# An earlier request for four weight units, idle products in the routing, and an earlier first product

### What does this kernel compute?

```python
def hierarchical_moe(h, ...):
    xt = rms_norm(h, norm_g).reshape(B * S, D)
    g_prob = softmax(xt @ w_group + b_group)            # 4 groups, the best is taken
    g_idx, g_w = argmax(g_prob), its probability
    e_logits = (xt @ w_router + b_router)[group g_idx]  # 8 experts in it
    top_p, top_i = top_k(softmax(e_logits), 2)
    gates = one_hot(expert ids) * g_w * top_p / sum(top_p)
    for each expert e:                                   # w_gate_up[e] 1024 x 1024, w_down[e] 512 x 1024
        a, b = split(xt @ w_gate_up[e])
        y += (silu(a) * b) @ w_down[e] * gates[:, e]

h = x
h = h + conformer_conv_module(h)     # rms_norm, pw1 (1024 -> 2048), a * sigmoid(gate),
                                     # 31-tap depthwise conv, layer_norm, silu, pw2 (1024 -> 1024)
h = h + hierarchical_moe(h, layer 0)
k, v = shared_mla_kv(h)
h = h + mla_attention_layer(h, k, v) # ends with the output product o @ w_o
h = h + hierarchical_moe(h, layer 1)
```

### Which lines change?

The two slots that hold `w_o` come last in layer 1's order of slots, so that units 4 to 7 take the zone's four slots; they wait for the fourth count of `o_done` (the heads' products of the second tile) and no longer for `wo_done`, which units 8 and 9 wait for. Four products of `ident` with the router's weights, whose result nobody reads, are added to each layer's routing: three ahead of the wait for the mask, one behind the position products. The depthwise rows have a semaphore and a group of transposes of their own, behind the transposes of `xn`; products m = 0 and 1 of `pw1` follow that group and do not wait for the copy `dwT`, which the later ones do. The normed input no longer waits for the copy of the parameter columns. A sigmoid of one column is added on ScalarE behind the first two norms. In layer 0 the transposes of the last tile come before the logits of the first. The two products of the expert counts, the arithmetic of the number of rounds and its four register loads come later.

```diff
         wr = sb("wr", [P, L, KD, NR])
+        wr_flat = wr[:, :, :, :].rearrange("p l k r -> p (l k r)")
         br = sb("br", [P, L, NR])
...
         EARLY = UNITS * (QUADS - 1)
-        slot_order = ((9, 0, 1, 2, 3, 6, 8, 4, 5, 7), (5, 4, 3, 2, 0, 1, 6, 7, 8, 9))
+        slot_order = ((9, 0, 1, 2, 3, 6, 8, 4, 5, 7), (5, 4, 3, 2, 6, 7, 8, 9, 0, 1))
         turn_last = [(EARLY % SLOTS + (u - 2)) % SLOTS for u in range(UNITS)]
...
         pos_in = sem("pos_in")
+        dw_in, dw_ready = sem("dw_in"), sem("dw_ready")
         rows_in, late_in, small_in, small2_in = sem("rows_in"), sem("late_in"), sem("small_in"), sem("small2_in")
...
                 if g == 4:
+                    sp.wait_ge(o_done, 4)
+                if g == 8:
                     sp.wait_ge(wo_done, 4)
...
             for r, n in ((0, 16), (16, CW - 16)):
-                act.dma_start(dw_rows[r:r + n, :], a["a_dw_w"][0][r:r + n, :]).then_inc(rows_in, 16)
+                act.dma_start(dw_rows[r:r + n, :], a["a_dw_w"][0][r:r + n, :]).then_inc(dw_in, 16)
             act.wait_ge(const_ready, 7)
...
-            act.wait_ge(cols_ready, 1)
+            nc.scalar.activation(warm[:, :], eps_c[:, :], ACT.Sigmoid)
+            act.wait_ge(dw_ready, 1)
             made, diags = iter(range(sum(CW - w0 for _, _, _, w0 in SUMS))), iter(range(CW))
...
-                act.wait_ge(rounds_ready, l + 1)
-                n_last = act.value_load(rounds_i[0:1, 0:1], min_val=1, max_val=ROUNDS)
                 for n in range(QUADS - 1):
...
                         nc.scalar.activation(cos[:, :, :], ang[:, :, :], ACT.Sin, scale=0.5).then_inc(trig, 1)
+                act.wait_ge(rounds_ready, l + 1)
+                n_last = act.value_load(rounds_i[0:1, 0:1], min_val=1, max_val=ROUNDS)
                 with act.Fori(0, n_last) as i:
...
             pe.wait_ge(const_ready, 7)
-            pe.wait_ge(rows_in, 16 * (len(early_rows) + 2))
-            nc.tensor.transpose(bank[7][:, 0:N_EARLY], rows_a[0:N_EARLY, :], ident[0:N_EARLY, 0:N_EARLY])
-            for m in range(KD):
-                ins = nc.tensor.transpose(bank[7][:, P + m * CW:P + (m + 1) * CW], dw_rows[0:CW, m * P:(m + 1) * P],
-                                          ident[0:CW, 0:CW])
-            ins.then_inc(cols_tr, 1)
+            pe.wait_ge(rows_in, 16 * len(early_rows))
+            nc.tensor.transpose(bank[7][:, 0:N_EARLY], rows_a[0:N_EARLY, :], ident[0:N_EARLY, 0:N_EARLY]).then_inc(cols_tr, 1)
...
                 across(b, xn)
-            pe.wait_ge(cols_ready, 1)
+            pe.wait_ge(dw_in, 32)
+            for m in range(KD):
+                ins = nc.tensor.transpose(bank[6][:, m * CW:(m + 1) * CW], dw_rows[0:CW, m * P:(m + 1) * P], ident[0:CW, 0:CW])
+            ins.then_inc(cols_tr, 1)
             pe.wait_ge(xT_ready, 4)
             for m in range(KD):
+                if m == 2:
+                    pe.wait_ge(dw_ready, 1)
                 if m >= 4:
...
+            def keep_awake(n):
+
+                for _ in range(n):
+                    nc.tensor.matmul(bank[7][:, :], ident[:, :], wr_flat[:, 0:HALF], start=True, stop=True)
+
             def logits(l, t):
...
             pe.wait_ge(xT_ready, 4 + 2)
-            logits(0, 0)
             pe.wait_ge(h_ready[1], 4)
             across(3, h)
+            logits(0, 0)
             pe.wait_ge(xT_ready, 4 + 4)
...
                 e = E[l]
+                keep_awake(3)
                 pe.wait_ge(mask_ready, l + 1)
...
                 nc.tensor.matmul(bank[5][:, NE:2 * NE], upto[:, :], picked[:, 1, :], start=False, stop=True).then_inc(pos_done, 1)
-                nc.tensor.matmul(bank[6][:, 0:NE], ones[:, :], picked[:, 0, :], start=True, stop=False)
-                nc.tensor.matmul(bank[6][:, 0:NE], ones[:, :], picked[:, 1, :], start=False, stop=True).then_inc(count_done, 1)
+                keep_awake(1)
...
                     down(n, landed, not first and not end)
+                    if first:
+                        pe.wait_ge(rounds_ready, l + 1)
                     scatter(n, first)
...
                 gather(0, False)
-                pe.wait_ge(rounds_ready, l + 1)
-                n_last = pe.value_load(rounds_i[0:1, 0:1], min_val=1, max_val=ROUNDS)
+                nc.tensor.matmul(bank[6][:, 0:NE], ones[:, :], picked[:, 0, :], start=True, stop=False)
+                nc.tensor.matmul(bank[6][:, 0:NE], ones[:, :], picked[:, 1, :], start=False, stop=True).then_inc(count_done, 1)
                 for n in range(QUADS - 1):
                     quad(n, lambda u: unit_landed(UNITS * n + u), n == 0)
+                n_last = pe.value_load(rounds_i[0:1, 0:1], min_val=1, max_val=ROUNDS)
                 with pe.Fori(0, n_last) as i:
...
             V.tensor_scalar(fills[:, :], iota[:, 0:PASSES], float(CAP), 0.5, ALU.mult, ALU.add)
-            dve.wait_ge(cols_tr, 1)
-            V.tensor_copy(cols[:, 0:N_EARLY], bank[7][:, 0:N_EARLY])
-            V.tensor_copy(dwT[:, :, :], bank[7][:, P:P + KD * CW].rearrange("p (m w) -> p m w", m=KD)).then_inc(cols_ready, 1)
-            dve.wait_ge(cols_ready, 1)
-
             def across(i, b, g):
...
                 V.tensor_scalar(xn[:, t, :], h[:, t, :], rn[:, t:t + 1], None, ALU.mult).then_inc(xn_ready, 1)
+                if t == 0:
+                    dve.wait_ge(cols_tr, 1)
+                    V.tensor_copy(cols[:, 0:N_EARLY], bank[7][:, 0:N_EARLY]).then_inc(cols_ready, 1)
+            dve.wait_ge(cols_ready, 1)
             for b in range(4):
                 across(0, b, "a_norm_g")
+            dve.wait_ge(cols_tr, 2)
+            V.tensor_copy(dwT[:, :, :], bank[6][:, 0:KD * CW].rearrange("p (m w) -> p m w", m=KD)).then_inc(dw_ready, 1)
+            dve.wait_ge(dw_ready, 1)
...
                 if n == 3:
-                    dve.wait_ge(cols_tr, 2)
+                    dve.wait_ge(cols_tr, 3)
                     V.tensor_copy(cols[:, N_EARLY:N_ROWS], bank[3][:, 0:N_ROWS - N_EARLY]).then_inc(cols_ready, 1)
...
+                tokens_in(0, f"ffn_norm_g{l}")
                 dve.wait_ge(count_done, l + 1)
...
                 V.tensor_scalar(rounds_i[:, :], cmx[:, 0:1], 1.0, None, ALU.add).then_inc(rounds_ready, 1)
-                tokens_in(0, f"ffn_norm_g{l}")
                 for q in range(1, PASSES):
...
                 link(V.tensor_tensor(oh1[:, :, :], oh1[:, :, :], oh2[:, :, :], ALU.add))
-                dve.wait_ge(rounds_ready, l + 1)
-                n_last = dve.value_load(rounds_i[0:1, 0:1], min_val=1, max_val=ROUNDS)
...
                     quad(n, n, n == 0)
+                dve.wait_ge(rounds_ready, l + 1)
+                n_last = dve.value_load(rounds_i[0:1, 0:1], min_val=1, max_val=ROUNDS)
                 with dve.Fori(0, n_last) as i:
```

### What did one profiled run look like?

The page is one execution under the profiler, slowest core; times in us unless marked ns, Lnnn a source line. Parts: engine busy times, 40 slices in busy tenths (PEclk is TensorE's granted clock), DMA queues, the critical chain, the costliest instruction groups (busy, mean ns, idle before and its releaser), DMA issues.

```text
span 1173.7 us, 11470 instructions
## 1 busy us (share of the span) xinstructions
PE 1055.6 (90%) x4866; PEld 505.6 (43%) x4866; DVE 243.8 (21%) x521; ACT 168.7 (14%) x427; POOL 58.2 (5%) x92
## 2 busy tenths in 40 slices
PE   6999799989898979898999897979898989798988
PEld 5885542424242424242555555424242424242424
DVE  4993411101010100010226314101010101010001
ACT  2775200000000000000236202000000000000000
POOL 2790000000000000000000000000000000000000
PEclk9999799999999999999999897999999999999999
DMA  9683599999999999999975009999999999999996
GB/s 320 183 359 143 215 383 428 428 427 428 429 427 429 428 428 427 428 428 421 385 298 215 1 1 369 421 428 428 428 428 427 427 428 427 428 427 429 427 422 277
DMA packets 63966, 430.72 MB, mean 367 GB/s; under 512 B 12086, under 2 KB 22413, under 8 KB 43180
## 3 DMA queue, kind: packets, MB, share of 16 engines
q1 hardware_dynamic: 63790, 429.86, 88.7%
q10 hardware_dynamic: 126, 0.14, 0.0%
HBM read 428.94 MB, written 1.05 MB: 366 GB/s over the span
## 4 chain that ended last, share of the span: by engine, by line
PE 55%; DMA 39%; DVE 3%; ACT 1%; issue 1%; SPq 0%; ACTq 0%; DVEq 0%
DMA zone<-in_w_gate_up_dram 21%; DMA ring<-in_w_gate_up_dram 18%; PE bank L845 13%; PE bank L827 11%; PE bank L879 10%; PE bank L745 5%; PE bank L1034 2%; PE bank L785 2%; PE bank L967 1%; PE bank L894 1%; PE bank L977 1%; PE bank L757 1%; PE bank L945 1%; ACT xT L610 1%; PE bank L951 1%
## 5 line engine op out<-in xcount | busy, mean ns | idle before, releaser
L845 PE MATMUL bank<-ring,zone 128*32 128x512 f32 x1184 | 327.9, 608 | 39.9 <-DMA ring<-in_w_gate_up_dram 25.9
L845 PE MATMUL bank<-zone 128*32 128x512 f32 x864 | 270.9, 613 | 33.5 <-DMA zone<-in_w_gate_up_dram 18.9
L845 PEld LDWEIGHTS bank<-ring,zone 128*32 128x32 f32 x1184 | 87.6, 112 | 216.2 <-issue 214.9
L879 PE MATMUL bank<-ring,xT 128*32 128x512 f32 x672 | 144.2, 593 | 4.2 <-ACT xT L610 4.2
L827 PEld LDWEIGHTS bank<-zone,xn 128*128 128x128 f32 x576 | 132.5, 324 | 14.1 <-issue 14.1
L845 PEld LDWEIGHTS bank<-zone 128*32 128x32 f32 x864 | 69.7, 113 | 158.9 <-issue 157.9
L827 PE MATMUL bank<-zone,xn 128*128 128x128 f32 x576 | 135.9, 398 | 0.5 <-DVE zone L1229 0.5
L1248 DVE TENSOR_TENSOR xT<-xT,bank 128x512 f32<-128x512 f32 x16 | 11.0, 688 | 474.5 <-PE bank L845 474.5
L879 PE MATMUL bank<-zone,xT 128*32 128x512 f32 x352 | 93.4, 594 | 3.3 <-ACT xT L610 3.3
L608 ACT ACTIVATE xT<-bank 128x512 f32<-128x512 f32 x16 | 9.6, 597 | 549.6 <-PE bank L845 549.6
L1253 DVE TENSOR_TENSOR h<-bank,h 128x512 f32<-128x512 f32 x64 | 44.3, 692 | 210.5 <-PE bank L894 210.5
(11 more groups left out here) (238 smaller groups left out, 624.3 us busy)
## 6 DMA issues: line engine op xcount, KB each, us to landing
ring<-in_w_gate_up_dram SPq DMA_DIRECT2D x74, 2048.0 KB, 35.2
zone<-in_w_gate_up_dram SPq DMA_DIRECT2D x54, 2048.0 KB, 35.4
ring<-in_w_down_dram SPq DMA_DIRECT2D x42, 2048.0 KB, 34.9
zone<-in_w_down_dram SPq DMA_DIRECT2D x22, 2048.0 KB, 35.8
ring<-in_a_pw_w_dram SPq DMA_DIRECT2D x8, 1024.0 KB, 11.8
ring<-in_a_pw_w_dram SPq DMA_DIRECT2D x2, 2048.0 KB, 11.4
ring<-in_w_o_dram SPq DMA_DIRECT2D x1, 4096.0 KB, 23.4
ring<-in_w_uq_dram SPq DMA_DIRECT2D x1, 2304.0 KB, 13.0
```

The source lines that it names most:

```text
L845: ins = nc.tensor.matmul(bank[b][s * CAP:(s + 1) * CAP, :], xs[:, k, s * CAP:(s + 1) * CAP], rhs[:, b * HALF:(b + 1) * HALF], start=(k == ...
L879: ins = nc.tensor.matmul(bank[2 + b][s * CAP:(s + 1) * CAP, :], hidT[:, k, s * CAP:(s + 1) * CAP], rhs[:, b * HALF:(b + 1) * HALF], start= ...
```

### How fast was the old version?

| | before |
|---|---|
| median of 3 runs | 1174.38 us (1172.61 to 1174.65) |
| the profiled execution | 1175.39 us, its span 1173.7 us |
| PE busy | 1055.6 us, 90% of the span |
| DVE, ACT, POOL busy | 243.8, 168.7, 58.2 us |
| mean granted clock of PE | 0.971 |
| read from HBM | 428.94 MB; 427 to 429 GB/s in most slices of the expert stages |
| transfers in the chain that ended last | 39% of the span, PE 55% |
| longest wait of the weight queue (SPq) | 70.0 us, for the output product L1034, once |

### Did it help?

Run time went down by 1.5%.

The changed kernel takes 1156.66 us (median of 4 runs, 1154.09 to 1160.33) against 1174.52 us before (4 runs, 1172.61 to 1175.69). The ratio is 0.9852, with a 95% interval of 0.9816 to 0.9888: 17 to 18 us faster. The profiled execution took 1159.08 us, its span 1157.4 us.

A forecast was written before the change was run, and what follows sets the result against it. The weight stream was taken to set the pace in both expert stages, so gains count where it starts or resumes earlier: 3.5 + 0.9 + 1 + 7 + 1 = 13.4 us, so 1161.0 us, range 1156.0 to 1167.5.

The forecast's parts named there:

- all five terms of the sum: Whole kernel: start 3.5, transposing tile 1 before its logits 0.9, routing 1, second layer 7, the routing's 1 there; 13.4 us.
- The early requests: Second layer: units 4 to 7 start at 691.24 instead of 705.25, 14.0 us sooner, of which 7 us are kept.
- the stream fills six slots in 29.4 us and then idles 7 us for gate-up: Second layer: slots full at about 721, next slot free at 727.8, 1.7 us after gate-up starts; 4.9 us a unit.
- The idle products: Routing: they end some 2.5 us before the mask and may not hold the clock; 1 us per layer taken.
- three of them take 1.3 us at full clock and 2.6 at half: Routing: the three idle products fit inside a 5.1 us idle time, so they delay nothing.
- The forecast took 4.2 us for a gather at full clock: First gather: 5.87 and 6.25 us for 32 products; its faster half took 2.1 us for 16, so 4.2.
- The start: Start: xn needs only the norm, so conv's products start at about 12 instead of 15.94; 3.5 us taken, all arriving.
- The reserve that the forecast made for a gap in the first dozen products: Start of conv: a gap inside the first dozen products may stay at its time, so 3.5 us was taken.
- The logits behind the transposes: Before the first expert stage: transposing tile 1 before its logits gives another 0.9 us.
- The way to slower: Last quads: the round count read just ahead stalls PE by more than early transfers give, 1178 us; slower 0.02.
- PE's waits for units: Both expert stages: the weight stream sets the pace, PE waiting 30 to 37 us for units in each quad.

### Why was the prediction right?

The prediction was 1161.0 us with a range of 1156.0 to 1167.5; measured were 1156.66 us, 0.7 us inside the fast end of the range. The mechanisms that it named are the ones that made the gain, but all five terms of the sum were sized wrongly, four too small and one too large: 13.4 us were forecast and 17.9 measured. That the median lies inside the range is partly luck: two of the four executions took 1154.1 and 1154.3 us, below it, and the profiled one, at 1159.1, lost 1.9 and 2.5 us in two places where the same program, traced again, did not.

**The main cause.** The two expert stages move their weights at 425 to 430 GB/s over most of their length, before and after; what changed is how long the stream stands still or waits ahead of them. The largest part is in the second layer. Asking for four units before the last output product instead of behind it lets the stream run on 14.7 us sooner, until the ten slots are full. With this part alone, on the old kernel, the time from the output product's end to the last addition fell from 465.3 to 456.7 us (8.6 us; fastest execution 1164.3 against 1172.6). With it alone taken out of the changed kernel, that time rose from 453.8 to 465.0 us (11.2 us; fastest 1164.6 against 1154.1). The 2.6 us between the two gains are the second layer's routing: while the requests are late, a faster routing there is worth nothing, because the stream has not yet filled the slots when gate-up frees the first (it moves 411 GB/s there, without a pause). Taken out one at a time, the early requests, the idle products and the new start raise the fastest execution by 10.6, 5.5 and 4.7 us. That is 20.8 us for the 18.5 between the kernels' fastest, and the second layer's routing, counted twice in it, is about the difference (2.6 us).

**The early requests: 7 us forecast, 8.6 to 8.8 measured.** The step that was mis-sized is that the stream fills six slots in 29.4 us and then idles 7 us for gate-up. The pause is real, but smaller: with this part alone it was about 4.5 to 5 us (10 GB/s from 721 to 725.5 us). In the whole changed kernel, whose gate-up comes 2.7 us sooner, it was 2.2 us. The six units went at 407 GB/s, not at the 428 of the steady part, and took about 31 us after a start of some 2 us, so less time was lost. Of the 14.7 us gained at the request (14.0 in the forecast), 5 were lost in the pause and about one in starting again (379 GB/s over the next 14.5 us, against 409).

**The idle products: 1 us a layer forecast, 2.5 and 2.7 measured.** The step that failed was that three of them take 1.3 us at full clock and 2.6 at half, so that the clock would have fallen again before the mask was there. A product here is two records, each of 0.85 us at half clock. Three products took some 5.1 us (6 x 0.85) and filled the wait for the mask, which had been 5.1 us of idle time, to its end. They did not hold a full clock, for it was at half while they ran (0.53 and 0.50 granted); it was back for what followed them. In layer 0 the three position products took 0.9 us instead of 1.5. The gather took 3.8 us, where it took 5.9 and 6.3 at granted clocks of 0.67 and 0.59. (The forecast took 4.2 us for a gather at full clock, twice its faster half of 2.1; that half had a granted clock of 0.87.) Without any idle product the stretches that hold the routing and the first gather are 2.5 us longer in layer 0 and 2.7 in layer 1, and the fastest execution is 1159.5 us instead of 1154.1. With one ahead instead of three, PE pauses for 3.3 us, the clock is at half when the mask comes, and the gain is gone altogether (1159.0 us). The Trainium skill, in "TensorE: Matmul & The Clock Gate", section "What's actually happening", says that "the default state is throttled, and activity releases the throttle"; the rows agree (0.50 over the wait without idle products, 1.00 for the gather with them). In "FP8 and Floating Point Precision", section "TensorE Precision Notes", the Trainium skill says that a product in true FP32 makes four passes through the array; an estimate from that page, 4 x 512 columns at 1.2 GHz and one column a cycle, is 1.71 us a product, and the two records of 0.85 us agree.

**The start: 3.5 us forecast, 3.9 to 5.0 measured.** That the first transpose waited for the depthwise rows, and that the gain reaches the first expert stage whole, held. The first product of `pw1` starts at 12.1 us instead of 15.9. With the start alone undone it starts at 16.5 us (against 12.1 and 11.5 in the changed kernel's two traces), nothing behind it gives the difference back, and the fastest execution is 1158.7 us instead of 1154.1. The reserve that the forecast made for a gap in the first dozen products was not needed, for it was no gap: PE was busy, at half the pace (10 records from 16 to 20 us in the trace of before, and 11 in every 2 us later). The granted clock reads 1.00 there, so that it was at half is read from the durations alone: the weight loads took 286 to 337 ns at first, and 190 ns later. In the changed kernel's first trace the loads of that stretch have a median of 310 ns, in its second of 190 ns, and the first 224 records take 50.5 and 48.6 us.

**The logits behind the transposes: 0.9 us forecast, 0.2 measured.** From the start of the last addition of conv to the first use of the logits it was 6.08 us and is now 5.90. The forecast counted the pause that the new order takes out and not what it puts in front. The pause of 1.25 us between the two halves of the logits is gone, and the 32 records take 4.4 us as before (1.71 + 2.70). But the first half used to start 0.4 us after the start of that addition and to run beside it; now it stands behind transposes that wait for the addition's result, and starts 1.5 us after it.

**What the forecast did not have.** In the changed kernel's first trace the first tile's output product ran at a granted clock of 0.69 and took 16.5 us for 32 records, where the trace before shows 14.0. The same kernel traced again, and four variants of it, show 14.0. So the change alone does not bring these 2.5 us. The Trainium skill, in "TensorE: Matmul & The Clock Gate", section "What's actually happening", says of the window over which the chip's activity monitor judges that "it doesn't reset when your kernel starts", so that the same program can meet the switch of the clock at different places. The two traces are in line with that, though nothing here tests it. The changed kernel's own cost at its best is told by its second trace, a span of 1152.3 us.

**The way to slower** that was named, the round count read just ahead of the last quads, did not show: the stretch from the second layer's gate-up to the end is 435.9 us with the early requests alone, where the round count is read at its old place, and 435.6 to 435.8 us in every trace with early requests where it is read late, and in the first layer it is 432.1 us from gate-up to the last scatter both before and after (578.32 - 146.19 and 570.94 - 138.84 us).

One reading of the forecast was too even: PE's waits for units were 30 to 37 us in most quads, as it said, but 28.7 us in the first of layer 0 and 19 us in the last of each layer. No term of the sum hangs on it.

### What carries over to other kernels?

When a stage is bound by its stream of weights, look at the pauses of the stream ahead of it: the place where the buffers run full decides which engine's time counts from then on, and an earlier request and a shorter path to the first freed buffer are worth more together (11.2 us) than the first alone (8.6 us). Order the buffers so that the ones which come free first are asked for first; the order makes the early request possible and was worth nothing without it (465.0 against 465.3 us). Idle products on TensorE pay when they cover the whole pause ahead of a dense burst; count their length from a record at the clock that they will really have, for a third of the cover brought nothing here.

### What did the runs show of the hardware?

- One idle product instead of three ahead of the mask brought not a third of the gain but none of it: PE stood still for 3.28 us, the granted clock was 0.50 when the mask came, and the gather took 5.2 us instead of 3.8.
- The same program met a half clock in different places: 16.49 or 13.97 us for the same 32 records of the output product, 50.4 or 48.6 us for the 224 of `pw1`.
- From 12 to 22 us the granted clock reads 1.00 in all eight traces, also where the first `pw1` products run at half the pace; there only the durations of their weight loads speak of a lower clock. Lowest, median and highest ns of the loads in the first 5.5 us of `pw1`, changed kernel, first trace and then its second:

```profile
L751 PEld LDWEIGHTS bank<-xT,ring x18: 190/310/337, 12.0 to 17.5; 128*128 128x128 f32 x18
```

```profile
L751 PEld LDWEIGHTS bank<-xT,ring x29: 186/190/190, 11.5 to 17.4; 128*128 128x128 f32 x29
```
